# A hybrid attention and state-space layer: the carried state enters the scan's input, and the bf16 copy in the LayerNorm comes straight from ScalarE

**Profiler page.** One profiled execution on the slowest core, in us unless ns is written; L12 is line 12 of the kernel. 1 busy time (PEld: TensorE's weight loads), 2 busy tenths in 40 slices (PEclk: granted clock), 3 DMA queues, 4 the chain that ended last, 5 costly groups with the idle time before them and its releaser, 6 DMA issues. The chain is left out here.

```text
span 1863.2 us, 37013 instructions; the slowest of 8 cores (1853.3 to 1863.2 us)
## 1 busy us (share of the span) xinstructions
PE 1156.7 (62%) x13536; PEld 706.2 (38%) x13536; DVE 818.9 (44%) x1834; ACT 562.9 (30%) x1174; POOL 511.5 (27%) x479
## 2 busy tenths in 40 slices
PE   0024245557556565656566665143899997999993
PEld 0011134445344344444344434121455443455441
DVE  3784255554544545353544544710222266322365
ACT  2121255644252534444443524130111111111111
POOL 3600334441434333324242423210100144000143
PEclk9997556667867685866667675576899998999997
DMA  6200555520021120202010101018333422333122
GB/s 196 67 1 0 121 115 117 124 54 6 31 51 51 31 64 7 69 2 69 2 58 2 61 5 45 4 36 259 85 69 69 108 91 91 81 68 68 35 79 80
DMA packets 139363, 119.74 MB, mean 64 GB/s; under 512 B 116304, under 2 KB 118736, under 8 KB 138320
## 3 DMA queue, kind: packets, MB, share of 16 engines
q1 hardware_dynamic: 137456, 100.06, 18.3%
q0 software_dynamic: 1728, 17.30, 5.7%
HBM read 110.58 MB, written 41.63 MB: 82 GB/s over the span
## 5 line engine op out<-in xcount | busy, mean ns | idle before, releaser
L251 PE MATMUL d_gb<-d_hT,d_wgu 128*128 128x512 bf16 (+1 forms) x2112 | 352.0, 330 | 59.6 <-DMA d_wgu<-wgu_nat 28.8
L251 PEld LDWEIGHTS d_gb<-d_hT,d_wgu 128*128 128x128 bf16 x2112 | 179.5, 99 | 232.4 <-issue 70.6
L251 PE MATMUL c_gb<-c_x0T,p_w_inb 128*128 128x256 bf16 x864 | 145.4, 326 | 63.0 <-ACT c_x0T L260 57.0
L272 DVE TENSOR_TENSOR d_actT<-d_gb,d_sgq 128x512 bf16<-128x512 f32 x132 | 73.4, 558 | 247.5 <-PE d_gb L251 243.6
L251 PE MATMUL d_gb<-d_wdn,d_actT 128*128 128x512 bf16 x792 | 171.3, 379 | 0.0
L260 ACT ACTIVATE d_sgq<-d_gb 128x512 bf16<-128x512 f32 x132 | 64.4, 490 | 299.3 <-PE d_gb L251 267.7
L260 ACT ACTIVATE c_x0T<-c_tp,p_gcol 128x128 bf16<-128x128 bf16 x272 | 124.3, 457 | 33.6 <-PE c_tp L256 11.4
L251 PEld LDWEIGHTS c_gb<-c_x0T,p_w_inb 128*128 128x128 bf16 x864 | 95.1, 115 | 95.5 <-issue 68.6
L272 POOL TENSOR_TENSOR d_rstd<-d_rstd,d_mhalf 128x1 f32<-128x1 f32 x18 | 9.9, 548 | 419.3 <-DVE d_rstd L277 419.3
L251 PEld LDWEIGHTS d_gb<-d_wdn,d_actT 128*128 128x128 bf16 x792 | 77.4, 98 | 93.0
L251 PE MATMUL c_gb<-c_x0T,p_w_kd 128*128 128x128 bf16 x640 | 68.1, 281 | 63.7 <-ACT c_qT L289 27.5
(11 more groups left out here) (231 smaller groups left out, 2040.7 us busy)
## 6 DMA issues: line engine op xcount, KB each, us to landing
d_wgu<-wgu_nat SPq DMA_DIRECT2D x88, 256.0 KB, 3.7
wgu_nat<-w_gate_up POOLq DMA_DIRECT2D x32, 352.0 KB, 6.5
r_sc<-c_z SPq DMA_DIRECT2D x18, 512.0 KB, 2.7
d_r1q<-r_sc SPq DMA_DIRECT2D x18, 512.0 KB, 3.7
c_xt<-xprev SPq DMA_DIRECT2D x16, 512.0 KB, 4.9
c_xt<-xmain SPq DMA_DIRECT2D x16, 512.0 KB, 3.9
y_main<-d_yo SPq DMA_DIRECT2D x16, 512.0 KB, 2.7
wdn_sc<-w_down POOLq DMA_DIRECT2D x22, 256.0 KB, 5.0
```

What stands on the lines that cost most here:

```text
L251: return self.op("pe", lambda e: e.matmul(out, lhsT=lhsT, rhs=rhs, start=start, stop=stop), reads, writes, dur)
L272: return self.op(eng, lambda e: e.tensor_tensor(out=out, in0=in0, in1=in1, op=op), reads, writes, self._edur(eng, out))
```

**Old kernel.**

| what | before |
|---|---|
| median of 3 runs | 1866.32 us (1864.59 to 1867.23) |
| profiled execution: its time, its span on the slowest core | 1864.71 us, 1863.2 us |
| spans of the 8 cores | 1853.3 to 1863.2 us |
| busy share of the span: PE, DVE, ACT, POOL | 62%, 44%, 30%, 27% |
| 200 to 440 us (mostly `xprev`): PE, DVE, ACT, POOL busy | 126.32, 107.05, 113.94, 86.43 us |
| 440 to 1160 us (mostly `xmain`): PE, DVE, ACT, POOL busy | 436.78, 344.46, 301.84, 252.61 us |
| granted PE clock in these two stretches | 0.64, 0.70 |
| 1258 to 1863 us (stage d): PE busy, granted clock | 522.81 us, 0.93 |

**Task.**

```python
bu_re = bu_re.at[:, 0].add(ab_re * h0r - ab_im * h0i)   # start state enters the first input
bu_im = bu_im.at[:, 0].add(ab_re * h0i + ab_im * h0r)
_, _, hr, hi = lax.associative_scan(combine, (a_re, a_im, bu_re, bu_im), axis=1)
y = einsum('blgp,gcp->blgc', hr, c_re) - einsum('blgp,gcp->blgc', hi, c_im)
y = y + d_skip * u;  y = gelu(y);  y = y * sigmoid(y @ w_glu + b_glu)
return y, hr[:, -1], hi[:, -1]
```

**Modification.** The carried state, times one chunk's power, is added to the first chunk's `S` before the rotation, so the scan's states contain it; `ssm_out` then only copies `H` into `Hprev`, and the carry to the next block is the last column of `H`. In `ln_tile` the bf16 tile `h16` is made by a ScalarE activation from the raw input, ahead of the normalisation in place, where GpSimd used to cast the normalised tile.

```diff
@@ ln_tile
+        h16 = xh16 if gi == 0 else hh16
+        P.act(h16[:], src_ap, AF.Identity, [xkey, kR, kN], [("h16", gi)], scale=rstd[:, 0:1], bias=nmr[:, 0:1])
         P.act(src_ap, src_ap, AF.Identity, [xkey, kR, kN], [xkey], scale=rstd[:, 0:1], bias=nmr[:, 0:1])
-        h16 = xh16 if gi == 0 else hh16
-        P.cp("pool", h16[:], src_ap, [xkey], [("h16", gi)])
@@ ssm_states
-    def ssm_states(seq_starts):
+    def ssm_states(seq_starts, inj_fn):
         s_compute()
         ns = len(seq_starts)
+        step = NCH // ns
+        hr, hi = inj_fn()
+        if ns > 1:
+            aTr = PcR_t[:, :, 1:2].broadcast_to([128, 16, ns])
+            aTi = PcI_t[:, :, 1:2].broadcast_to([128, 16, ns])
+            cmul_tab(inj_r[:], inj_i[:], aTr, aTi, hr, hi, it0[:], it1[:], "ij")
+            ir, ii = inj_r[:], inj_i[:]
+        else:
+            cmul_tab(inj_r[:, :, 0], inj_i[:, :, 0], PcR_t[:, :, 1], PcI_t[:, :, 1], hr, hi, it0[:, :, 0], it1[:, :, 0], "ij")
+            ir, ii = inj_r[:, :, 0:1], inj_i[:, :, 0:1]
+        P.tt("dve", S_r[:, :, ::step], S_r[:, :, ::step], ir, ALU.add, ["S_r", "ijr"], ["S_r"])
+        P.tt("dve", S_i[:, :, ::step], S_i[:, :, ::step], ii, ALU.add, ["S_i", "iji"], ["S_i"])
@@ cmul_tab: the same six operations, without the keys H_r, H_i, M_r, M_i, G_r, G_i
@@ ssm_carry_prompt
-        cmul_tab(inj_r[:, :, 0], inj_i[:, :, 0], aLr_t[:], aLi_t[:], Hc_r[:], Hc_i[:], it0[:, :, 0], it0[:, :, 1], "cy")
-        P.tt("dve", Hc_r[:], inj_r[:, :, 0], H_r[:, :, NCH - 1], ALU.add, ["cyr", "H_r", "Hprev"], ["Hin"])
-        P.tt("dve", Hc_i[:], inj_i[:, :, 0], H_i[:, :, NCH - 1], ALU.add, ["cyi", "H_i", "Hprev"], ["Hin"])
+        P.cp("dve", Hc_r[:], H_r[:, :, NCH - 1], ["H_r", "Hprev", "ijr", "iji"], ["Hin"])
+        P.cp("dve", Hc_i[:], H_i[:, :, NCH - 1], ["H_i", "Hprev", "ijr", "iji"], ["Hin"])
@@ ssm_out
-        if ns > 1:
...
-        else:
-            hrb = hr.unsqueeze(2).broadcast_to([128, 16, NCH])
-            hib = hi.unsqueeze(2).broadcast_to([128, 16, NCH])
-            cmul_tab(M_r[:], M_i[:], PcR_t[:], PcI_t[:], hrb, hib, G_r[:], G_i[:], "hp")
-        P.tt("pool", Hprev[:, :, 0, 1:NCH], H_r[:, :, 0:NCH - 1], M_r[:, :, 1:NCH], ALU.add, ["H_r", "hpr"], ["Hprev"])
-        P.tt("dve", Hprev[:, :, 1, 1:NCH], H_i[:, :, 0:NCH - 1], M_i[:, :, 1:NCH], ALU.add, ["H_i", "hpi"], ["Hprev"])
-        P.cp("pool", Hprev[:, :, 0, ::step], M_r[:, :, ::step], ["hpr", "Hprev"], ["Hprev"])
-        P.cp("pool", Hprev[:, :, 1, ::step], M_i[:, :, ::step], ["hpi", "Hprev"], ["Hprev"])
+        P.cp("act", Hprev[:, :, 0, 1:NCH], H_r[:, :, 0:NCH - 1], ["H_r"], ["Hprev"])
+        P.cp("pool", Hprev[:, :, 1, 1:NCH], H_i[:, :, 0:NCH - 1], ["H_i"], ["Hprev"])
+        hr3 = hr if ns > 1 else hr.unsqueeze(2)
+        hi3 = hi if ns > 1 else hi.unsqueeze(2)
+        P.cp("dve", Hprev[:, :, 0, ::step], hr3, ["Hin", "Hprev"], ["Hprev"])
+        P.cp("dve", Hprev[:, :, 1, ::step], hi3, ["Hin", "Hprev"], ["Hprev"])
```

More of the change, by code:

```diff
@@ L680, in _build @@
     it0 = P.sb("it0", [128, 16, 4], F32)
+    it1 = P.sb("it1", [128, 16, 4], F32)
     y32 = P.sb("y32", [128, NST], F32)
@@ L865, in cmul_tab @@
     def cmul_tab(dst_r, dst_i, tr_, ti_, hr, hi, tmp_r, tmp_i, kd_):
-        P.tt("dve", dst_r, tr_, hr, ALU.mult, ["PcR", "aT", "Hin", "H_r", "H_i"], [kd_ + "r", "M_r"] if kd_ == "hp" else [kd_ + "r"])
-        P.tt("pool", tmp_r, ti_, hi, ALU.mult, ["PcI", "aT", "Hin", "H_r", "H_i"], [kd_ + "tr", "G_r"] if kd_ == "hp" else [kd_ + "tr"])
+        P.tt("dve", dst_r, tr_, hr, ALU.mult, ["PcR", "aT", "Hin"], [kd_ + "r"])
+        P.tt("pool", tmp_r, ti_, hi, ALU.mult, ["PcI", "aT", "Hin"], [kd_ + "tr"])
         P.tt("dve", dst_r, dst_r, tmp_r, ALU.subtract, [kd_ + "r", kd_ + "tr"], [kd_ + "r"])
-        P.tt("dve", dst_i, tr_, hi, ALU.mult, ["PcR", "aT", "Hin", "H_r", "H_i"], [kd_ + "i", "M_i"] if kd_ == "hp" else [kd_ + "i"])
-        P.tt("pool", tmp_i, ti_, hr, ALU.mult, ["PcI", "aT", "Hin", "H_r", "H_i"], [kd_ + "ti", "G_i"] if kd_ == "hp" else [kd_ + "ti"])
+        P.tt("dve", dst_i, tr_, hi, ALU.mult, ["PcR", "aT", "Hin"], [kd_ + "i"])
+        P.tt("pool", tmp_i, ti_, hr, ALU.mult, ["PcI", "aT", "Hin"], [kd_ + "ti"])
         P.tt("dve", dst_i, dst_i, tmp_i, ALU.add, [kd_ + "i", kd_ + "ti"], [kd_ + "i"])
     def ssm_carry_prompt():
-        cmul_tab(inj_r[:, :, 0], inj_i[:, :, 0], aLr_t[:], aLi_t[:], Hc_r[:], Hc_i[:], it0[:, :, 0], it0[:, :, 1], "cy")
-        P.tt("dve", Hc_r[:], inj_r[:, :, 0], H_r[:, :, NCH - 1], ALU.add, ["cyr", "H_r", "Hprev"], ["Hin"])
-        P.tt("dve", Hc_i[:], inj_i[:, :, 0], H_i[:, :, NCH - 1], ALU.add, ["cyi", "H_i", "Hprev"], ["Hin"])
+        P.cp("dve", Hc_r[:], H_r[:, :, NCH - 1], ["H_r", "Hprev", "ijr", "iji"], ["Hin"])
+        P.cp("dve", Hc_i[:], H_i[:, :, NCH - 1], ["H_i", "Hprev", "ijr", "iji"], ["Hin"])
     def ssm_out(seq_starts, inj_fn):
@@ L1011, in _build @@
         front(xmain[s * NST:(s + 1) * NST, :], True, True)
-        ssm_states([0])
+        ssm_states([0], lambda: (Hc_r[:], Hc_i[:]))
         ssm_out([0], lambda: (Hc_r[:], Hc_i[:]))
@@ L1067, in _build @@
     starts = [0, 8, 16, 24]
-    ssm_states(starts)
+    ssm_states(starts, lambda: (Hs_r[:], Hs_i[:]))
     ssm_out(starts, lambda: (Hs_r[:], Hs_i[:]))
[L1070 to L1074, removed]
+    P.cp("dve", Ho_r[:], H_r[:, :, 7::8], ["H_r"], ["Ho"])
+    P.cp("dve", Ho_i[:], H_i[:, :, 7::8], ["H_i"], ["Ho"])
     P.dma("sp", "sso", lambda e: e.dma_start(out=sre_s, in_=Ho_r[:]), reads=["Ho"], final=True)
```

**Estimate beforehand.** No engine is full in stage c; a chain of handoffs bounds its blocks. Gains of 41 us (H to Hprev), 20 us (earlier pass) and near 10 us (later LayerNorms) sum to 71 us: 1798 us, range 1762 to 1840 us.

**Outcome.** Faster: a run takes 3.7% less time than it did.

| what | before | after |
|---|---|---|
| median | 1866.01 us (10 runs) | 1799.31 us (9 runs) |
| ratio, 95% interval | 1 | 0.963 (0.9614 to 0.9646) |
| core 6: span of the profiled execution | 1854.8 us | 1785.0 us |
| core 6, 260 to 400 us (earlier pass): ACT, POOL busy | 70.23, 61.42 us | 77.70, 42.53 us |
| core 6, 440 to 1160 us (main pass): PE, ACT, POOL busy | 435.73, 300.85, 251.61 us | 463.65, 351.54, 191.21 us |

The changed kernel is 3.7% faster, 69 us of 1866 us (1866.01 x 0.037). In some executions, the profiled one of the changed kernel among them, the cores of one die ran at a lower clock (0.75 beside 0.80) and took longer, so every ratio here is one of the other executions, and the rows after the change are those of core 6 on the undisturbed die, beside core 6 of the kernel before.

The account below looks back on a forecast made before the run.

Parts of the forecast that it names:

- TensorE's wait of 95.8 us for Hprev: Stage c, nine blocks: 10.6 us each, nearly all waiting for GpSimd's last write of Hprev; shortening H to Hprev shortens the block.
- 7.0 us fall to about 2 us per block: Way from the end of H_i to Hprev's last cast: 7.0 us in block 7, about 2 us left with handoffs.
- the halves that were taken from the full-width rows: Copies into Hprev: half a full tile on ScalarE (full 1.24 us), half on GpSimd (full 1.04 us).
- The two small additions ahead of the rotation: Before the scan in each of nine blocks: they cost 0.4 us, leaving a net gain of 4.6 us.
- The product of the carried state: Ahead of the two small additions: this product has its operands a block earlier.
- 41 us were forecast: Shorter way from H to Hprev, less the additions: net 4.6 us in each of nine blocks, 41 us.
- The freed buffer of xt: Earlier pass: buffer free some 4.5 us sooner, 1.24 us more ScalarE per tile; half taken, 2.5 us in eight blocks, 20 us.
- A hop that leaves each LayerNorm: Later blocks: a GpSimd hop goes from each LayerNorm; a third of 1 us on 36 tiles, near 10 us, may show.
- The way to slower: Scheduler orders ScalarE badly: 52 added passes of 1.24 us, 64 us, in the chain against 41 us: 1889 us; slower 0.08.
- the sum of 71 us: Whole kernel: 41 us from H to Hprev, 20 us in the earlier pass, near 10 us in later LayerNorms; stage d unchanged.

Follow-up runs that it names:

- the LayerNorm part alone: The kernel before with only the changed ln_tile, bf16 tile from ScalarE, carried state still corrected after the scan: 1856.6 us beside 1871.32 us, ratio 0.9911.

**Why the prediction was right in the sum and wrong in one of its terms.**

The main cause of the measured outcome is the shorter way from the scan's states H to the bf16 tile Hprev that TensorE waits for, once in each of nine blocks. From the end of H_i to the first product with Hprev it took 64.9 us in all before the change and 15.5 us after it. With the carry moved into the scan's input alone, and the LayerNorm as before, the kernel took 44 us less (1828.09 us beside 1871.32 us). With the old correction's six operations put back on that way in the changed kernel, and every other instruction in the same place, 45 us came back (1854.11 us beside 1871.32 us, a ratio of 0.987 in place of 0.963), and that stretch alone had grown, by 46.0 us.

- *TensorE's wait of 95.8 us for Hprev, 10.6 us in each of nine blocks, marks the way that shortens the block.* Right about the way, wrong about the share. On core 6 the wait was 7.9 us in each main block and 32.0 us in the last one, of short sequences; in all it fell from 96.6 to 34.0 us, of which 26.6 us still stand in that last block. The wait before one product is also no measure of the way: with the six operations put back it stayed at 33.3 us, and TensorE stood 6.4 us in place of 1.3 us before the products just ahead, for a cast of uP, the SSM's input tile, that VectorE had behind the six. So it is shown that these operations between H and the products cost their whole length, and not shown how much of it was the wait for Hprev and how much VectorE's time.
- *7.0 us fall to about 2 us per block.* Right, and a little better: from the end of H_i to the first product 7.1 us fell to 1.7 us. The two wide copies took 0.61 and 0.60 us, about the halves that were taken from the full-width rows, and one of them hid beside the end of H_i.
- *The two small additions ahead of the rotation cost 0.4 us a block.* Near enough as a sum, though not as two operations of 0.2 us. From the last copy of S to the first scan, core 6 took 60.7 us over nine blocks before and 66.9 us with the carry's part alone, 0.7 us a block; in the changed kernel it took 61.4 us, beside 60.8 us with the LayerNorm part alone. The second addition took 1.25 us in every main block, held up beside GpSimd's product, but VectorE's next product stands behind the same work of GpSimd without it (below). What was not foreseen is 9.2 us behind the last scan with the carry's part alone (46.8 to 56.0 us), where VectorE's order had changed too. The product of the carried state did have its operands early, as was said. Since the way itself gave more, 50 us, the part alone still gave 44 us where 41 us were forecast.
- *The freed buffer of xt gives 2.5 us in each of eight earlier blocks, 20 us.* This step failed. The buffer did come free at the end of ScalarE's pass, without GpSimd's cast. Yet from the first to the last reduction of the pass a block took about 24 us on core 6 before and after (23.8 and 23.9 us), and the first main block had its S 3.6 us later. The price of the buffer was read from its own rows, and that it set the length of the block was taken for granted. A new wait of 4.22 us stood on rstd instead; with that wait taken away by a second set of statistics the kernel took 1805.7 us beside 1872.23 us (a ratio of 0.9665, where the change by itself has 0.963), no gain over the change, and a wait of 7.59 us for the load stood in its place. A second tile and PSUM bank for the transposed input changed nothing either (1800.42 us beside 1868.04 us, 0.963 again). Leaving out ScalarE's pass in place, which nothing reads in these blocks, gave about 7 us (1794.6 us beside 1872.23 us, a ratio of 0.9595), with intervals that touch. What sets the length of these blocks stays open.
- *A hop that leaves each LayerNorm is worth 10 us on 36 tiles in the main pass.* The size was low, and the rows point to another reason. The LayerNorm part alone gave 17 us (1856.6 us beside 1871.32 us), and the stretch from the last copy of S to the end of H_i in the main pass fell by 18.0 us, won amid the scans, while other stretches grew. In the order that the list scheduler found, ScalarE's 4.31 us of copies of the transposed input no longer stand whole ahead of an attention chunk's exponentials, and VectorE's wait for that chunk amid its scans fell from 2.96 to 0.56 us. This was read from two timelines and not tried by itself.
- *The way to slower, ScalarE's added passes all in the chain.* This did not come. ScalarE became 50.7 us busier between 440 and 1160 us (300.85 to 351.54 us), in part because more blocks fall into that time, and no stretch of the main pass grew. With the LayerNorm part alone, what lies between the SSM's last write and the next block's S did grow, by 6.0 us; what for was not tried.

So the sum of 71 us met the measured 69 us because a term of 20 us that came to nothing was made up: by the LayerNorm part of the main pass, 7 us over its 10, by the SSM part, 3 us over its 41, and by some 8 us that the two parts gave together and not apart (44 and 17 make 61), which is about as much as the intervals of the three ratios leave open. The middle of the range was hit partly by luck. The sum was loose besides: half of 4.5 us in eight blocks is 18 us, a third of 1 us on 36 tiles is 12 us, and 1866.32 us less 71 us is 1795 us, not 1798 us.

**What to carry to other kernels.**

Where every engine is half idle and one of them waits in each block for the same tile, count what stands between that tile's last input and its last write: moving a correction ahead of a scan, to where its operands lie ready, can give its whole length back. Before a freed buffer is priced, look for what the next stage would wait for if the buffer were free already; here taking away one wait after another left the block as long as it was. Where a scheduler fixes the order, changing one operation moves others, so put the old work back under the new order to tell the two apart, and then look where the wait comes back: here it was before another product than the one that was watched.

**What the runs showed of the hardware that was not expected.**

Timeline after, third main block, core 6: the additions of the carried state and the products beside them on GpSimd.

```profile
600.83 0.19 DVE L272 TENSOR_TENSOR c_S_r<-c_S_r,c_inj_r 128x16 f32<-128x16 f32 x1 [5.18 <-ACT c_S_r L289]
601.12 0.69 DVE L272 TENSOR_TENSOR c_M_r<-c_S_r,p_cosMt 128x512 f32<-128x512 f32 x1
601.16 1.77 POOL L272 TENSOR_TENSOR c_G_i<-c_S_r,p_sinMt 128x512 f32<-128x512 f32 x1 [5.77 <-DVE c_S_r L272]
...
601.73 1.25 DVE L272 TENSOR_TENSOR c_S_i<-c_S_i,c_inj_i 128x16 f32<-128x16 f32 x1
```

Two additions of the same size, 128x16, took 0.19 and 1.25 us, and so it was in each main block. The second started 0.6 us into a GpSimd product of two tiles and ended at 602.98, right after it (602.93): VectorE's small operation waited for the rest of GpSimd's. GpSimd's product itself took 1.77 us beside VectorE's product of 601.12. In the changed kernel with the old correction's operations put back, a GpSimd product of the same size that began (638.23) while VectorE stood took 1.26 us, and VectorE's operation that began behind it (638.37) took 1.67 us in place of 0.69 us.

The Trainium skill says the same in "Trainium Architecture — The Big Picture", section "What this means for kernel authors": only the port pair that VectorE and GpSimd share contends on the engine side, and "it's an exclusive lock (not a bandwidth split)". This trace agrees, with 1.25 us for an operation of 0.19 us.

As an instruction, a small operation that starts while GpSimd works on two SBUF tiles is therefore priced by what is left of GpSimd's operation and not by its own size. The way to the scans did not grow by that much. The same place with the LayerNorm part alone, which has no additions there:

```profile
621.37 1.77 POOL L272 TENSOR_TENSOR c_G_i<-c_S_r,p_sinMt 128x512 f32<-128x512 f32 x1 [6.72 <-ACT c_S_r L289]
621.93 1.75 DVE L272 TENSOR_TENSOR c_M_i<-c_S_i,p_cosMt 128x512 f32<-128x512 f32 x1
```

Here VectorE's product M_i is the one that stands behind GpSimd, 1.75 us in place of the 0.69 us that it takes in the changed kernel, where it starts after the addition (603.08). So from the last copy of S to the first scan the nine blocks took 61.4 us with the additions and 60.8 us without on core 6.
